# Modulation units moved ahead of attention, w_out's first unit loaded before units 32 to 39, and z's normalization moved to ScalarE, in a two-layer diffusion trunk

## What was changed

Plain units 12 and 13 are used right behind the input projection, 14 behind the transposes of q and k, 15 between the first two score blocks; the twelve head blocks hold units 16 to 31. The load of w_out's first unit stands in the order between units 31 and 32, where it stood behind unit 39. GpSimd makes z's reciprocal deviation before o's; VectorE makes -mean times it (`s_zm`); ScalarE normalizes z from PSUM (`s_zc`), which VectorE did, behind `split(WOUT)`; VectorE then applies gain and offset, behind o's scaling. The banks of the plain sums alternate anew.

```diff
@@ -49,9 +49,9 @@
     return first_of(e) + u if u < 4 else first_of(e + 1) + u if e + 1 < NE else 6 * NE - 6 + u
 
 
-PLAIN_BEFORE = (0, 6, 10, 62)
-PLAIN_N = (8, 4, 28, 8)
-PLAIN_0 = tuple(sum(PLAIN_N[:i]) for i in range(4))
+PLAIN_BEFORE = (0, 6, 10, 11, 62)
+PLAIN_N = (8, 4, 20, 8, 8)
+PLAIN_0 = tuple(sum(PLAIN_N[:i]) for i in range(5))
 PLAIN_AT = tuple(g + q for g, q in zip(PLAIN_BEFORE, PLAIN_0))
 STREAM = (14, 66)
 
@@ -291,12 +291,13 @@
         s_sq, s_rstd, s_h = sem("sq_sum"), sem("rstd"), sem("h_ready")
         s_tp, s_th, s_tl = sem("transposed"), sem("t_hi"), sem("t_lo")
         s_sig, s_z, s_qkv = sem("sigmoid"), sem("glu"), sem("qkv_out")
+        s_zm, s_zc = sem("z_minus_mean"), sem("z_centred")
         s_zp, s_rope = sem("pads_zero"), sem("rope")
         s_cw = sem("taps_transposed_then_ready")
         s_cach, s_kv = sem("cache_in"), sem("kv_stored")
         s_atp, s_aT, s_sc, s_nm, s_p = sem("qk_transposed"), sem("qk_T"), sem("scores"), sem("neg_max"), sem("probs")
         s_w, s_wtp, s_wT, s_pv, s_o = sem("weights"), sem("w_transposed"), sem("w_T"), sem("pv"), sem("o_out")
-        s_lam, s_rso, s_on = sem("lam_dots_then_exps"), sem("o_rstd_then_z_rstd"), sem("o_normed")
+        s_lam, s_rso, s_on = sem("lam_dots_then_exps"), sem("z_rstd_then_o_rstd"), sem("o_normed")
         s_tap, s_prod, s_ptap = sem("taps_added"), sem("tap_products"), sem("tap_products_added")
         s_ztp, s_zv, s_zn, s_zs = sem("z_transposed"), sem("z_var"), sem("z_normed"), sem("z_silu")
         s_yo, s_y = sem("proj_added"), sem("y_ready")
@@ -414,9 +415,11 @@
                 if j == 6:
                     mod_loads(8, 12)
                 load(ring(WIN + j), win[:, :, 256 * col:256 * col + 256], k=8)
-            mod_loads(12, 40)
+            mod_loads(12, 32)
             wout = w_out_even[0].rearrange("(p k) n -> p k n", p=128)
-            for j in range(4):
+            load(ring(WOUT), wout[:, :, 0:256], k=8)
+            mod_loads(32, 40)
+            for j in range(1, 4):
                 load(ring(WOUT + j), wout[:, :, 256 * j:256 * j + 256], k=8)
             sp.wait_ge(s_par, 32)
             for l in range(2):
@@ -603,10 +606,10 @@
                     pool.wait_ge(s_bmod, 160)
                     load_gate(0)
 
+                    pool.wait_ge(s_zv, 3)
+                    root(small[:, 57:60], small[:, 48:54].rearrange("p (t s) -> p s t", s=2)[:, 1, :], small[:, 60:63], 1.0, 3, s_rso)
                     pool.wait_ge(s_o, 12)
                     root(small[:, 24:36], small[:, 12:24], small[:, 36:48], 1.0 / 128, 12, s_rso)
-                    pool.wait_ge(s_zv, 3)
-                    root(small[:, 57:60], small[:, 48:54].rearrange("p (t s) -> p s t", s=2)[:, 1, :], small[:, 60:63], 1.0, 3, s_rso)
 
                 finish(2 * l + 1)
                 pool.wait_ge(s_mdone, 32 * l + 16)
@@ -705,7 +708,7 @@
 
                 r, kp = plain_ring(q), q % 4
                 pe.wait_ge(s_raw[r % RAW], 16 * (r // RAW + 1))
-                if q == 16:
+                if q == 12:
                     pe.wait_ge(s_mrow, 3)
                 if kp == 0 and q >= 20:
                     pe.wait_ge(s_pev, q // 4 - 4)
@@ -852,6 +855,8 @@
                         pe.wait_ge(s_qkv, i + 1)
                         qkv_unit(6 + i, 4 * (i % 2))
 
+                    for q in (12, 13):
+                        plain(q, 7)
                     pe.wait_ge(s_qkv, 6)
                     pe.wait_ge(s_cach, 64)
                     srcs = [h[:, 0, 512:1024], h[:, 0, 0:512], ck[:, :], h[:, 1, 512:1024], h[:, 2, 512:1024],
@@ -894,15 +899,17 @@
                             last = mm(ps[:, 4 + u % 2, 384:512], wT[:, u % 2, 128 * j:128 * j + 128], vs[j], j == 0, j == n - 1)
                         last.then_inc(s_pv, 1)
 
+                    plain(14, 7)
                     pe.wait_ge(s_aT, 7)
                     scores(0)
+                    plain(15, 7)
                     scores(1)
                     for u in range(12):
                         if u + 2 < 12:
                             scores(u + 2)
                         values_in(u)
-                        for q in range(12 + 20 * u // 12, 12 + 20 * (u + 1) // 12):
-                            plain(q, 6 + (q // 4 - 3) % 2)
+                        for q in range(16 + 4 * u // 3, 16 + 4 * (u + 1) // 3):
+                            plain(q, 6 + (q // 4) % 2)
                         values(u)
 
                     pe.wait_ge(s_p, 24)
@@ -914,7 +921,7 @@
                             last = nc.tensor.transpose(ps[:, t, 128 * cc:128 * cc + 128], conv[:, cc, c0:c0 + 128], ident)
                         last.then_inc(s_ztp, 1)
                     for q in range(32, 40):
-                        plain(q, 7 - (q - 32) // 4)
+                        plain(q, 6 + (q // 4) % 2)
 
                     def cat_ready(t):
                         if t == 0:
@@ -1290,6 +1297,7 @@
                                                  accum_out=small[:, 88 + 2 * u + cc:89 + 2 * u + cc]).then_inc(s_p, 1)
 
                     exps(0)
+                    rows(0, 7)
                     for u in range(12):
                         t, hd = divmod(u, 4)
                         n = 128 if t == 0 else 384
@@ -1298,9 +1306,9 @@
                         products(18 + (TAPS - 18) * u // 8, 18 + (TAPS - 18) * (u + 1) // 8 if u < 8 else 0)
                         if u == 8:
                             act.wait_ge(s_ptap, TAPS - 1)
-                        for q in range(12 + 20 * u // 12, 12 + 20 * (u + 1) // 12):
+                        for q in range(16 + 4 * u // 3, 16 + 4 * (u + 1) // 3):
                             if q % 4 == 3:
-                                rows(q // 4 - 3, 6 + (q // 4 - 3) % 2)
+                                rows(q // 4 - 3, 6 + (q // 4) % 2)
                         act.wait_ge(s_wtp, u + 1)
                         if u >= 2:
                             act.wait_ge(s_pv, u - 1)
@@ -1312,13 +1320,18 @@
                         act.wait_ge(s_ach, u + 1)
                         nc.scalar.activation(dst, ps[:, 4 + u % 2, 384:512], ACT.Copy,
                                              scale=small[:, 136 + 2 * u:137 + 2 * u]).then_inc(s_o, 1)
+                    split(WOUT)
+                    act.wait_ge(s_zv, 3)
+                    act.wait_ge(s_rso, 2)
                     for t in range(TB):
-                        if t == 2:
-                            split(WOUT)
+                        act.wait_ge(s_zm, t + 1)
+                        nc.scalar.activation(cat[:, t, 0:512], ps[:, t, :], ACT.Identity, bias=small[:, 60 + t:61 + t],
+                                             scale=small[:, 57 + t:58 + t]).then_inc(s_zc, 1)
+                    rows(5, 6)
+                    for t in range(TB):
                         act.wait_ge(s_zn, t + 1)
                         nc.scalar.activation(cat[:, t, 0:512], cat[:, t, 0:512], ACT.Silu).then_inc(s_zs, 1)
-                    rows(5, 7)
-                    rows(6, 6)
+                    rows(6, 7)
                     t_hi(1)
                     for j in range(3):
                         split(WOUT + 1 + j)
@@ -1734,20 +1747,21 @@
                         nc.vector.bn_aggr(small[:, 48 + 2 * t:50 + 2 * t], rt[:, 6 * t:6 * t + 6]).then_inc(s_zv, 1)
 
                     link(nc.vector.tensor_scalar(sub[:], sub[:], 1.0 - LAM_INIT, None, ALU.mult))
+                    dve.wait_ge(s_zv, 3)
                     dve.wait_ge(s_rso, 1)
+                    for t in range(TB):
+                        nc.vector.scalar_tensor_tensor(out=small[:, 60 + t:61 + t], in0=small[:, 48 + 2 * t:49 + 2 * t], scalar=-1.0,
+                                                       in1=small[:, 57 + t:58 + t], op0=ALU.mult, op1=ALU.mult).then_inc(s_zm, 1)
+                    dve.wait_ge(s_rso, 2)
                     for u in range(12):
                         t, hd = divmod(u, 4)
                         x = cat[:, t, 512 + 128 * hd:640 + 128 * hd]
                         last = nc.vector.scalar_tensor_tensor(out=x, in0=x, scalar=small[:, 24 + u:25 + u], in1=sub[:],
                                                               op0=ALU.mult, op1=ALU.mult)
                     last.then_inc(s_on, 1)
-
-                    dve.wait_ge(s_zv, 3)
-                    dve.wait_ge(s_rso, 2)
                     for t in range(TB):
                         z = cat[:, t, 0:512]
-                        link(nc.vector.tensor_scalar(z, ps[:, t, :], small[:, 48 + 2 * t:49 + 2 * t], small[:, 57 + t:58 + t],
-                                                     ALU.subtract, ALU.mult))
+                        dve.wait_ge(s_zc, t + 1)
                         link(nc.vector.tensor_tensor(z, z, lnb[:, 0, :], ALU.mult))
                         nc.vector.tensor_tensor(z, z, lnb[:, 1, :], ALU.add).then_inc(s_zn, 1)
                     rest(WOUT)
```

## The program it belongs to

```python
def ada_params(cond, w_mod_l, b_mod_l):
    m = jax.nn.silu(cond) @ w_mod_l + b_mod_l
    return jnp.split(m, 6, axis=-1)

def even_mixer(h, w_in, w_out, conv_w, conv_b, ln_g, ln_b, subln_g, lam, lam_init, ctx_k=None, ctx_v=None):
    p = h @ w_in
    ...                                   # u, q, k, v are cut from p; a, gate from u
    z = a * jax.nn.sigmoid(gate)
    z = jax.nn.silu(layer_norm(depthwise_conv(z, conv_w, conv_b), ln_g, ln_b))
    ...                                   # o = differential attention of q, k, v (4 heads)
    o = rms_norm(o, subln_g) * (1.0 - lam_init)
    out = jnp.concatenate([z, o.reshape(B, L, D_ATTN)], axis=-1) @ w_out

def reference(...):
    for l in range(DEPTH):
        ...                               # shifts, scales and gates from ada_params; h = modulate(rms_norm(y))
        y = y + g1 * mixer(h)
        y = y + g2 * hier_moe(modulate(rms_norm(y), sh2, sc2))
```

## Where the time went without the edit

| what | value |
|---|---|
| median of 3 runs | 995.85 (993.99 to 998.49) |
| the profiled execution, its own time | 992.69 |
| its span | 990.9 |
| mean granted TensorE clock in it | 0.938 |
| busy: PE, DVE, POOL, ACT | 88%, 42%, 32%, 19% |
| DMA engines, 198 to 215 of the span | share 1.02 and 1.03, 418 and 353 GB/s |

### Profiler output for the unedited kernel

How to read it: one execution, slowest core, us unless ns; L and a number is a source line. 1 busy time by engine, 2 the same in 40 slices (tenths; PEclk the granted TensorE clock), 3 DMA queues, 4 the chain that set the end, 5 groups by cost and what they waited for, 6 DMA issues and landing times.

```text
span 990.9 us, 27486 instructions
## 1 busy us (share of the span) xinstructions
PE 867.0 (88%) x12274; PEld 642.1 (65%) x12274; DVE 413.2 (42%) x650; ACT 192.7 (19%) x385; POOL 319.4 (32%) x345
## 2 busy tenths in 40 slices
PE   4699987769969999999999577996899999999973
PEld 1599953449836677777776434695476777777752
DVE  1569988665363311212121652135514121121345
ACT  2544256433210000101001022123000010000101
POOL 3337834140032334343542111001332434434131
PEclk8899988878969999999999888998899999999997
DMA  9994729998189999999999798015799999999951
GB/s 359 309 380 134 271 97 358 368 368 323 30 336 347 413 413 416 416 418 413 413 408 411 284 329 317 1 43 232 277 392 408 414 413 416 415 412 417 412 177 64
DMA packets 82680, 317.68 MB, mean 321 GB/s; under 512 B 15971, under 2 KB 34807, under 8 KB 57904
## 3 DMA queue, kind: packets, MB, share of 16 engines
q1 hardware_dynamic: 59840, 272.12, 69.6%
q0 software_dynamic: 17120, 40.78, 11.3%
q10 hardware_dynamic: 5648, 3.75, 1.2%
HBM read 305.35 MB, written 22.71 MB: 331 GB/s over the span
## 4 chain that ended last, share of the span: by engine, by line
PE 73%; DMA 11%; DVE 8%; ACT 3%; issue 2%; ACTq 1%; POOL 1%; SPq 0%; DVEq 0%; POOLq 0%
PE ps L688 72%; DMA wrow<-wcd 2%; DMA raw<-in_w_mod 2%; DMA raw<-in_w_in_even 2%; DMA h<-ysl,die 2%; DMA raw<-in_w_fnet 1%; DMA raw<-in_w_out_even 1%; DMA ysl<-yrow,stab 1%; ACTq L1187 1%; DVE y L1839 1%; DVE share L1817 1%; PE ps L884 0%; PE ps L746 0%; ACT H L1142 0%; DVE h L1871 0%
## 5 line engine op out<-in xcount | busy, mean ns | idle before, releaser
L688 PE MATMUL ps<-wring,xT 128*32 128x256 f32 x6144 | 338.2, 379 | 6.1 <-DVE xT L1792 3.6
L688 PEld LDWEIGHTS ps<-wring,xT 128*32 128x32 f32 x6144 | 238.3, 110 | 100.1 <-DVE xT L1792 4.5
L688 PE MATMUL ps<-wring,hT 128*32 128x256 f32 x3072 | 172.5, 379 | 1.9 <-issue 1.9
L642 POOL DMA_INDIRECT ysl<-yrow,stab x84 | 83.8, 998 | 253.2 <-ACT yrow L1363 226.5
L688 PEld LDWEIGHTS ps<-wring,hT 128*32 128x32 f32 x3072 | 121.0, 110 | 47.1 <-issue 2.8
L1799 DVE TENSOR_TENSOR hid<-ps,sg 128x384 f32<-128x384 f32 x32 | 17.8, 556 | 285.8 <-ACT sg L1357 285.8
L688 PE MATMUL ps<-H,hTh 128*128 128x256 f32 x336 | 98.6, 293 | 0.0
L634 POOL DMA_INDIRECT xg<-xs,stab x84 | 85.7, 1021 | 37.0 <-issue 31.6
L688 PE MATMUL ps<-H,hTl 128*128 128x256 f32 x336 | 96.3, 287 | 0.0
L688 PE MATMUL ps<-L,hTh 128*128 128x256 f32 x336 | 96.2, 286 | 0.0
L1357 ACT ACTIVATE sg<-ps 128x384 f32<-128x384 f32 x32 | 15.7, 490 | 340.2 <-PE ps L688 340.2
(11 more groups left out here) (270 smaller groups left out, 879.2 us busy)
## 6 DMA issues: line engine op xcount, KB each, us to landing
wring<-in_w_gate_exp SPq DMA_DIRECT2D x64, 1024.0 KB, 12.6
wring<-in_w_up_exp SPq DMA_DIRECT2D x64, 1024.0 KB, 13.4
wring<-in_w_down_exp SPq DMA_DIRECT2D x64, 1024.0 KB, 16.4
raw<-in_w_mod SPq DMA_DIRECT2D x48, 1024.0 KB, 11.0
raw<-in_w_in_even SPq DMA_DIRECT2D x10, 1024.0 KB, 15.7
par<-modd POOLq DMA_DIRECT2D x10, 1024.0 KB, 10.3
raw<-in_w_out_even SPq DMA_DIRECT2D x4, 1024.0 KB, 13.0
raw<-in_w_fnet SPq DMA_DIRECT2D x4, 1024.0 KB, 13.7
```

The source lines that it names most:

```text
L642: pool.indirect_dma_start(out=ysl4, out_offset=bass.IndirectOffsetOnAxis(ap=stab[:, 16 * s + e:16 * s + e + 1], axis=0), in_=yrow3[:, s, : ...
L688: return nc.tensor.matmul(out, a, b, start=start, stop=stop)
```

## Measured

About level: a run takes 0.49% more time than it did.

The changed kernel took 1000.14 us (median of 20 runs, 994.37 to 1006.38), the kernel before 994.73 in runs beside it. The ratio is 1.0049 with a 95% interval of 1.0028 to 1.0070: slower by about 5 us. The profiled execution took 998.34, its span was 996.5 (990.9 before), its mean granted clock 0.942 (0.938 before).

What follows compares the result with a forecast made beforehand. The stream of 1 MB units was taken to bound the kernel around attention; a projection start at about 232 against 224.92 gave +7 us, less a microsecond for attention: 1002.0 us, range 996.5 to 1008.0.

Steps and rivals of the forecast that it cites:

- the shared slot: Unit 37's load waits for VectorE's remainder of w_out's first unit, behind all work on z, until about 215.
- The loads restart 9 us earlier: Before attention: unit 12 is used at about 131 instead of 139, ending the loading pause 9 us earlier.
- Attention ends near 197 or a microsecond earlier: Head blocks lose four plain units but start some 3 us later; end within a microsecond or two of before.
- VectorE ends the remainder at about 215: After attention: statistics to 201.3, roots to about 205.2, o's scaling 3.24, gain and offset 4.3, remainder 2.29.
- DMA stands idle from about 200 until then: After attention: DMA, ahead by then, idles from about 200 until units 37 to 39 go out at 215.
- Unit 37 lands 4.9 us after its issue and the last of the three at 225: Behind the remainder: first load needs 4.9 us, the others some 2.8 each, so unit 39 lands at about 225.
- 7 to 8 us from there to the projection: Plain 39, copy-out, cat's transposes and rounding take 7 to 8 us; projection starts at about 232, against 224.92.
- The delay reaches the end undiminished: Behind the projection's start DMA has slack, so the +7 us, less a microsecond for attention, stays to the end.
- The strongest way to the other side: After attention: the blocked slot costs nothing and the 9 us head start shows, about 988; faster by over 0.5%: chance 0.08.
- The rivals: Theories set after measuring: z's work or GpSimd's roots end too late, or early plain units delay attention; no chances given.

## Review

### Why the prediction was right, and which step was off

The forecast was 1002 us with a range of 996.5 to 1008, and slower by over 0.5% with a chance of 0.77; measured were 1000.14 us, slower by 0.49% by the ratio (0.28 to 0.70) and by 5.4 us by the medians, so the loss is sure and its side of the 0.5% isn't. The forecast added 6 us to 995.85, the median of 3 runs; of the 1.9 us that it was too high, 1.1 is that the 20 runs beside the changed kernel gave 994.73. The main cause is the shared slot: w_out's first unit, loaded between units 31 and 32 of `w_mod`, holds the slot of the ring that unit 37 needs until VectorE has made its remainder (its half of the split of that unit), and VectorE makes it last of all, at 210.81 to 213.09. With only that remainder moved ahead of z's work the kernel took 989.42 us, 10.7 less. With only the new load order put on the kernel before, that kernel went from 994.62 to 999.59.

Step by step:

- The loads restart 9 us earlier: right. The next load went out at 132.00 in place of 141.19. With only units 12 to 15 used ahead of attention and the load order as before, the time was 988.74 against 994.62, which shows what the head start is worth when nothing takes it back. Of its 9 us 3.7 were left at the last unit of `w_mod` in that kernel (208.28 against 212.01).
- Attention ends near 197 or a microsecond earlier: nearly right, 2.1 us earlier (the transposes of the convolution at 195.52 in place of 197.59).
- VectorE ends the remainder at about 215: 213.1. The difference is the earlier end of attention. The terms behind it held: o's scaling was forecast from 205.2 and came at 203.1, with 3.24 as forecast, and gain and offset took 4.5 where 4.3 were forecast.
- DMA stands idle from about 200 until then: right, 23 GB/s from 203 to 215 against 353 before. The Trainium skill says in "DMA: Bandwidth & Descriptors", section "Anatomy of one DMA — SWDGE (gpsimd) path", that the DMA engines never wait on semaphores and that any such wait is kept at the issuing sequencer. By that, a load held back also holds back all that stand behind it in the program; the trace agrees, as w_out's other three units went out only from 214.56 on, right behind units 37 to 39, though the last unit of `w_mod` in their slots, unit 36, had been used by 205.8.
- Unit 37 lands 4.9 us after its issue and the last of the three at 225: used at 218.29, 5.2 after the remainder's end, and at 223.43.
- 7 to 8 us from there to the projection: right, 7.6 (223.43 to 231.02). Before it was 12.6 (212.01 to 224.65), as w_out's first unit came last. So the last unit of `w_mod` is 11.4 us later, and 5.0 of that come back because w_out's first unit is there already: this is what the new order was to give.
- The delay reaches the end undiminished, 6 us with attention's microsecond taken off: the step that was a little off in the profile, and the medians don't show by how much. The projection's part began 6.4 us later (231.02 against 224.65), but VectorE's first product of it only 5.3 later, as TensorE spent less time at the lower clock there (last section). Behind that the difference moved both ways: it was 7.1 us at VectorE's product for the last expert of the first layer (546.64 against 539.57) and 5.6 at the end of the spans. The medians are 5.4 apart. A single profile of each kernel can't say what becomes of one microsecond over the 750 that follow. VectorE's first product, in the kernel before and in the changed one:

```profile
237.10 1.09 DVE L1610 TENSOR_TENSOR tmp<-ps,par 128x256 f32<-128x256 f32 x3 [2.97 <-PE ps L688]
```

```profile
242.38 1.09 DVE L1623 TENSOR_TENSOR tmp<-ps,par 128x256 f32<-128x256 f32 x3 [2.97 <-PE ps L691]
```

- The strongest way to the other side, 988 us if the slot cost nothing, was somewhat too large a gain: 988 is 7.9 under the 995.85 that the forecast started from, and with the remainder moved ahead the kernel took 989.42, 5.2 under the 994.62 beside it. In that kernel too the slot wasn't free at once: the remainder ended at 200.98, and unit 37 was used at 206.19.

The rivals fell. In the kernel with the remainder moved ahead z's work ended at 212.28, 0.7 later than in the changed one, and it was still 10.7 us faster, so z's end was not what counted. With z's normalization back on VectorE and GpSimd's roots in the old order, but the loads in the new one, the kernel still took 998.96. And units 12 to 15 ahead of attention, alone, made the kernel faster (988.74 against 994.62).

### What to carry to other kernels

In a ring, an earlier load is also an earlier claim on a slot. Before a transfer is moved ahead, find which later transfer falls on its slot, who frees it and where that stands in its engine's program; if the freeing work isn't moved as well, every load behind it stands still. Here the changed kernel beat the one before only with the slot's last reader moved too, and even then it was no faster than with the load left where it was (989.42 against 988.74).

### What the runs showed of the hardware

Two things that had not been reckoned with.

A large VectorE subtraction holds up a small GpSimd operation. The reciprocal roots of z's three deviations (a GpSimd TENSOR_TENSOR on 128x3 elements) took 0.88 us in the changed kernel at 199.56. In the kernel with the remainder moved ahead the same operation took 2.81, from 198.91 to 201.72, while VectorE's 128x2048 subtraction of two SBUF tensors ran from 198.69 to 200.98. The GpSimd operation ended 0.74 after VectorE's, about its own length alone. So o's scaling, which waits for the next root, began 1.3 us later than in the changed kernel (204.40 against 203.11), though attention had ended 0.5 us earlier. The Trainium skill says in "SBUF — State Buffer", section "SBUF: two separate sides", that VectorE with two SBUF inputs and a GpSimd operation that reads SBUF lock each other out for a whole instruction; the trace agrees. Beside short operations nothing of it showed: in the kernel before the same roots took 0.85 while VectorE ran its twelve 128x128 products of two SBUF tensors (3.24 us from 201.52, some 0.27 each). The roots in the changed kernel and in the kernel before:

```profile
199.56 0.88 POOL L501 TENSOR_TENSOR small<-small,cst 128x3 f32<-128x3 f32 x1
```

```profile
201.78 0.85 POOL L498 TENSOR_TENSOR small<-small,cst 128x3 f32<-128x3 f32 x1
```

The length of TensorE's slow start varies from kernel to kernel. In the projection a matmul of 256 columns shows 0.41 us at the half clock (1.2 GHz) and 0.28 at the full one (2.4 GHz). Before, TensorE had done nothing for 6.02 us ahead of the projection, and its matmuls were slow from 224.92 to 230.6; in the changed kernel it had stood idle for 3.01 us, and they were slow from about 231.7 to 234.9. The windows of the kernel before:

```profile
220.00:226.00 6.00, 1.35 (x6) 1.26 (x7) 4.53 (x7) 5.71 (x8) 0.80 (x2) 0.53 1.06 392
226.00:231.00 5.00, 5.00 (x27) 5.00 (x27) 4.79 (x6) 0.91 (x1) 0.00 (x0) 0.54 0.44 122
231.00:236.00 5.00, 5.00 (x55) 4.82 (x54) 0.18 (x2) 0.00 (x0) 0.00 (x0) 1.00 0.98 408
```

and of the kernel after:

```profile
226.00:231.00 5.00, 2.01 (x18) 1.82 (x17) 3.68 (x6) 4.34 (x7) 1.52 (x2) 1.00 1.05 352
231.00:236.00 5.00, 4.98 (x28) 4.92 (x29) 4.47 (x3) 2.29 (x2) 0.00 (x0) 0.66 1.03 393
```

In 5 us of the first kernel's slow stretch TensorE got through 27 matmuls, in 5 us at the full clock through 55, of which 16 have only 20 columns. In three kernels with 2.56 to 2.62 us of idle time ahead of the projection (the remainder moved ahead; the new load order alone; z's normalization back on VectorE) there was no slow stretch at its start: in the first of them the granted clock from 220 to 226 was 1.00. But the idle time alone doesn't set the length. With the early units alone TensorE stood idle for 5.99 us, about as long as before, and its matmuls were slow from 220.89 to about 224.1 only, 3.2 us and not 5.7; its window:

```profile
220.00:226.00 6.00, 5.11 (x30) 5.03 (x31) 5.44 (x5) 3.16 (x2) 0.00 (x0) 0.65 0.66 258
```

What else sets it these runs don't show. Its effect on the next product is plain: with the load order alone changed the projection began 9.0 us later than before and VectorE's first product of it 6.7 later (243.78 against 237.10). A delay ahead of a dense stage is thus not carried through it to the microsecond.
